# The last two expert blocks of a decoder step added by one-hot products, and their sums loaded onto x1 earlier

**Trace summary.** One profiled execution on the slowest core, in us unless ns is written; L12 is line 12 of the kernel. 1 busy time (PEld: TensorE's weight loads), 2 busy tenths in 40 slices (PEclk: granted clock), 3 DMA queues, 4 the chain that ended last, 5 costly groups with the idle time before them and its releaser, 6 DMA issues.

```text
span 1497.2 us, 24360 instructions
## 1 busy us (share of the span) xinstructions
PE 1444.5 (96%) x9408; PEld 1291.9 (86%) x9408; DVE 1014.4 (68%) x1288; ACT 770.8 (51%) x912; POOL 194.5 (13%) x104
## 2 busy tenths in 40 slices
PE   7999999999999999999998999999999999999993
PEld 7999999999999999999997478888888888888761
DVE  4246646757777787423025688888888888888767
ACT  4245545444434433311110167777888777777664
POOL 0000000000000000234330001211111222222030
PEclk9999999999999999999999999999999999999997
DMA  7321231322213312643545699999999999999999
GB/s 271 112 89 57 86 113 61 95 90 86 89 56 114 115 58 73 224 149 139 171 151 202 220 377 346 380 398 390 382 376 376 390 390 392 382 386 398 400 282 210
DMA packets 78877, 339.62 MB, mean 227 GB/s; under 512 B 12422, under 2 KB 23286, under 8 KB 50010
## 3 DMA queue, kind: packets, MB, share of 16 engines
q1 hardware_dynamic: 72482, 315.54, 56.0%
q0 software_dynamic: 6320, 23.00, 6.4%
HBM read 317.82 MB, written 40.73 MB: 239 GB/s over the span
## 4 chain that ended last, share of the span: by engine, by line
PE 85%; DVE 6%; DMA 4%; ACT 3%; issue 2%; POOL 0%; ACTq 0%; POOLq 0%; SPq 0%; DVEq 0%
PE BANK L1832 13%; PE BANK L1833 13%; PE BANK L1834 13%; PE BANK L2196 7%; PE BANK L2198 7%; PE BANK L2197 7%; PE BANK L2251 4%; PE BANK L2249 4%; PE BANK L2250 4%; PE BANK L2179 2%; PE BANK L2209 2%; DMA X<-y_rows 2%; PE BANK L1974 1%; PE BANK L1850 1%; PE BANK L2071 1%
## 5 line engine op out<-in xcount | busy, mean ns | idle before, releaser
L1832 PE MATMUL BANK<-XH,HI 128*128 128x260 f32 x1746 | 503.2, 288 | 1.9 <-DVE RT L1505 1.3
L1701 DVE TENSOR_TENSOR LOB<-RAWB,HIB 128x2048 fp32r<-128x2048 f32 x196 | 448.6, 2292 | 72.6 <-ACT HIB L1065 72.0
L1833 PE MATMUL BANK<-XL,HI 128*128 128x260 f32 x1746 | 495.6, 284 | 0.0
L1834 PE MATMUL BANK<-XH,LO 128*128 128x260 f32 x1746 | 495.1, 284 | 0.0
L1065 ACT ACTIVATE HIB<-RAWB 128x2048 fp32r<-128x2048 f32 x196 | 376.4, 1922 | 84.3 <-PE BANK L2198 69.1
L1832 PEld LDWEIGHTS BANK<-XH,HI 128*128 128x128 f32 x1746 | 331.6, 190 | 3.2 <-issue 2.3
L1833 PEld LDWEIGHTS BANK<-XL,HI 128*128 128x128 f32 x1746 | 331.4, 190 | 0.6
L1834 PEld LDWEIGHTS BANK<-XH,LO 128*128 128x128 f32 x1746 | 331.3, 190 | 0.0
L2196 PE MATMUL BANK<-HIB,XGH 128*128 128x512 f32 x512 | 201.7, 394 | 4.2 <-issue 2.9
L2198 PE MATMUL BANK<-LOB,XGH 128*128 128x512 f32 x512 | 200.1, 391 | 0.0
L2197 PE MATMUL BANK<-HIB,XGL 128*128 128x512 f32 x512 | 199.9, 390 | 0.0
(11 more groups left out here) (391 smaller groups left out, 1684.1 us busy)
## 6 DMA issues: line engine op xcount, KB each, us to landing
RAWB<-in_w_down SPq DMA_DIRECT2D x68, 1024.0 KB, 9.6
RAWB<-in_w_gate SPq DMA_DIRECT2D x67, 1024.0 KB, 8.8
RAWB<-in_w_up SPq DMA_DIRECT2D x67, 1024.0 KB, 7.9
RAW<-in_w_in SPq DMA_DIRECT2D x39, 1024.0 KB, 4.9
RAW<-in_w_out SPq DMA_DIRECT2D x16, 1024.0 KB, 6.2
Y<-in_xT SPq DMA_DIRECT2D x8, 520.0 KB, 9.2
RT<-in_xT SPq DMA_DIRECT2D x16, 260.0 KB, 6.0
y_rows<-NDIST SPq DMA_DIRECT2D x5, 832.0 KB
```

What stands on the lines that cost most here:

```text
L1701: dve.tensor_tensor(LOB[:, s, :], RAWB[:, r, :], HIB[:, s, :].bitcast(F32), ALU.subtract).then_inc(b_lo[s], 1)
L1832: pe.matmul(bank, hw[:, c, :], h, start=(c == 0), stop=False)
L1833: pe.matmul(bank, hw[:, c, :], l, start=False, stop=False)
L1834: ins = pe.matmul(bank, lw[:, c, :], h, start=False, stop=(c == KC - 1))
```

**Old kernel.**

| what | value |
|---|---|
| median of three runs | 1499.54 us (1497.37 to 1499.72) |
| the profiled execution, its own time | 1499.04 us |
| span of the profile | 1497.2 us |
| mean granted TensorE clock | 0.986 of full speed |
| TensorE matmuls (PE) busy | 1444.5 us, 96% |
| VectorE (DVE) busy | 1014.4 us, 68% |
| ScalarE (ACT) busy | 770.8 us, 51% |
| GpSimd (POOL) busy | 194.5 us, 13% |
| chain that ended last | PE 85%, DVE 6%, DMA 4%, ACT 3%, issue 2% |

**Computes.**

```python
def hier_moe(x, w_group, b_group, w_router, b_router, w_gate, w_up, w_down):
    ...
    h = jax.nn.silu(jnp.einsum('td,edf->tef', xf, w_gate)) * jnp.einsum('td,edf->tef', xf, w_up)
    y = jnp.einsum('tef,te,efd->td', h, gate.astype(h.dtype), w_down)

# in layer():
    x = layer_norm(ALPHA * x + mix, ln1_g[l], ln1_b[l])      # x1
    ffn = hier_moe(x, ...)
    x = layer_norm(ALPHA * x + ffn, ln2_g[l], ln2_b[l])      # the outputs yp, ys
```

**Patch.** The outputs of both last blocks stay in SBUF, each as a high part (`YAH`, `YBH`, written by ScalarE) and a low part (`YAL`, `YBL`, made by VectorE with `out_lo`), all in fp32r. Two sets of one-hot matrices, for `last` and for `nb`, are made during the last gate and up products, and each one-hot product of before (one fp32 matmul) becomes four fp32r matmuls that add up in one bank. The four scatters of block `last` and their index arithmetic are gone. The loads that add `y_rows` onto `X2` now wait for the scatter of the block before `last` only: the first two are issued then, the third and the fourth behind the second and the fourth column group of the down products of `last`.

```diff
@@ pool
             pool.wait_ge(b_yw, 16 * last)
-            passed(pool)
-            pool.tensor_copy(YIXC[:, :], YIX[:, bass.ds(last - 1, 1)]).then_inc(b_iy, 1)
-            pool.wait_ge(b_iy, last)
-            passed(pool)
-            for n in range(4):
-                ins = pool.tensor_scalar(YIX4[:, n:n + 1], YIXC[:, :], 4, n, ALU.mult, ALU.add)
-            ins.then_inc(b_iy, 1)
-            pool.wait_ge(b_iy, last + 1)
-            passed(pool)
-            for n in range(4):
-                pool.wait_ge(b_y, 4 * last - 1 + n)
-                passed(pool)
-                pool.indirect_dma_start(
-                    out=y_quarters, out_offset=bass.IndirectOffsetOnAxis(ap=YIX4[:, n:n + 1], axis=0),
-                    in_=YO[:, 512 * n:512 * n + 512], in_offset=None,
-                    bounds_check=last_quarter, oob_is_err=False, compute_op=ALU.add).then_inc(b_yw, 16)
-            in8 = "(g r) (c n) -> (r c) g n"
-            pool.wait_ge(b_yw, 16 * nb + 48)
             passed(pool)
             pool.wait_ge(s_y0, 1 + 16 * (NT + NF + 1))
             pool.wait_ge(b_xg, 16 * last)
             passed(pool)
             for i in range(NF):
+                if i >= 2:
+                    pool.wait_ge(b_used, 12 * last + 2 + 2 * i)
+                    passed(pool)
                 pool.dma_start(out=X2[:, i, :], in_=y_rows[128 * i:128 * i + 128, :], accum_op=ALU.add).then_inc(f_in[i], 16)
@@ act
             bhi(10, 0, last)
-            act.wait_ge(b_yw, 16 * last)
-            column_copy(0, 8, last)
+            column_copy(0, 8, last, YAH)
...
             bhi(2, 0, nb)
-            column_copy(0, 0, nb, YO2, LAST_DOWN_BANK)
+            act.wait_ge(b_yw, 16 * last)
+            column_copy(0, 0, nb, YBH, LAST_DOWN_BANK)
...
@@ dve
+            def owners(k, x):
+                i = k - 1
+                if k == 0:
+                    done(dve.tensor_copy(TOKF[:, x:x + 1], YIX[:, bass.ds(last - 1 + x, 1)]))
+                elif i < NF:
+                    ts(OWN[x][:, i, :], IOS[:, :], float(CAP + 128 * i), TOKF[:, x:x + 1], ALU.add, ALU.is_equal)
+                else:
+                    ins = ts(OWN8[x][:, :], IOS[:, 0:DB], float(CAP + SEQ), TOKF[:, x:x + 1], ALU.add, ALU.is_equal)
+                    if x == 1:
+                        ins.then_inc(f_add, 1)
+
+            def out_lo(n, j, lo, high, banks):
+                dve.wait_ge(b_y, 4 * j - 1 + n)
+                cols = slice(512 * n, 512 * n + 512)
+                dve.tensor_tensor(lo[:, cols], BANK[:, banks[n], :], high[:, cols].bitcast(F32), ALU.subtract).then_inc(b_xl, 1)
+
             h_lo(last - 1)
             for i in range(2, 10):
                 blo(i, 0, last)
+                for x in range(2):
+                    if 3 <= i < 3 + NF + 2:
+                        owners(i - 3, x)
...
-            for n in range(3):
+            for n in range(2):
                 blo(n, 0, nb)
-
-            blo(3, 0, nb)
-            done(dve.tensor_copy(TOKF[:, :], YIX[:, bass.ds(last, 1)]))
-            for i in range(NF):
-                ts(OWN[:, i, :], IOS[:, :], float(CAP + 128 * i), TOKF[:, 0:1], ALU.add, ALU.is_equal)
-            ts(OWN8[:, :], IOS[:, 0:DB], float(CAP + SEQ), TOKF[:, 0:1], ALU.add, ALU.is_equal).then_inc(f_add, 1)
+            for n in range(2):
+                out_lo(n, last, YAL, YAH, DOWN_BANK)
+                blo(2 + n, 0, nb)
+            for n in range(2, 4):
+                out_lo(n, last, YAL, YAH, DOWN_BANK)
+            for n in range(4):
+                out_lo(n, nb, YBL, YBH, LAST_DOWN_BANK)
@@ pe
+            def owned(bank, own, n):
+                cols = slice(512 * n, 512 * n + 512)
+                pe.matmul(bank, own[0], YAH[:, cols], start=True, stop=False)
+                pe.matmul(bank, own[0], YAL[:, cols], start=False, stop=False)
+                pe.matmul(bank, own[1], YBH[:, cols], start=False, stop=False)
+                pe.matmul(bank, own[1], YBL[:, cols], start=False, stop=True).then_inc(f_p, 1)
+
             pe.wait_ge(f_add, 1)
             for n in range(4):
-                pe.wait_ge(b_y, 4 * nb - 1 + n)
-                pe.matmul(BANK[:, last_bank(0, n), :], OWN[:, 0, :], YO2[:, 512 * n:512 * n + 512], start=True, stop=True).then_inc(f_p, 1)
+                pe.wait_ge(b_xl, 4 * nb + 5 + n)
+                owned(BANK[:, last_bank(0, n), :], [w[:, 0, :] for w in OWN], n)
...
```

More of the change, by code:

```diff
@@ L125, in build @@
     y_rows = nc.dram_tensor("y_rows", [T, D], F32, kind="Internal").ap()
-    y_quarters = y_rows.rearrange("t (c n) -> (t c) n", c=4)
     z_rows = nc.dram_tensor("z_rows", [DB, D], F32, kind="Internal").ap()
@@ L225, in build @@
     Z8 = sb("Z8", [DB, D], F32, O_RING + 57344)
-    YO2 = sb("YO2", [128, D], F32, O_M + 8192)
+    YAH = sb("YAH", [128, D], F32R, O_M + 8192)
+    YAL = sb("YAL", [128, D], F32R, O_M + 16384)
+    YBH = sb("YBH", [128, D], F32R, O_M + 24576)
+    YBL = sb("YBL", [128, D], F32R, O_M + 32768)
     HTH2 = sb("HTH2", [128, 4, 128], F32R, O_M)
     HTL2 = sb("HTL2", [128, 4, 128], F32R, O_M + 2048)
-    OWN = sb("OWN", [128, NF, 128], F32, O_M + 34816)
+    OWN = [sb(f"OWN{x}", [128, NF, 128], F32R, O_M + 4096 + 2048 * i) for i, x in enumerate("AB")]
     X2 = sb("X2", [128, NF, D], F32, O_PR)
@@ L235, in build @@
     W8 = sb("W8", [128, 2, 64], F32, O_8 + 1024)
-    OWN8 = sb("OWN8", [128, DB], F32, O_8 + 3584)
-    TOKF = sb("TOKF", [128, 1], F32, O_8 + 3648)
+    OWN8 = [sb(f"OWN8{x}", [128, DB], F32R, O_8 + 3584 + 32 * i) for i, x in enumerate("AB")]
+    TOKF = sb("TOKF", [128, 2], F32, O_8 + 3648)
     BANK = nc.alloc_psum_tensor("BANK", [128, 8, 512], F32)
@@ L431, in build @@
         YIXC = small("YIXC", [128, 1], I32)
-        YIX4 = small("YIX4", [128, 4], I32)
         EBC = small("EBC", [TT, MAXB + 1, 16])
@@ L750, in _ @@
             last_token = pool.to_reg(T - 1)
-            last_quarter = pool.to_reg(4 * T - 1)
             def gather(j, rows, into=XG):
@@ L796, in _ @@
                     scatter(j)
+            in8 = "(g r) (c n) -> (r c) g n"
             pool.wait_ge(b_yw, 16 * last)
-            passed(pool)
-            pool.tensor_copy(YIXC[:, :], YIX[:, bass.ds(last - 1, 1)]).then_inc(b_iy, 1)
-            pool.wait_ge(b_iy, last)
-            passed(pool)
-            for n in range(4):
-                ins = pool.tensor_scalar(YIX4[:, n:n + 1], YIXC[:, :], 4, n, ALU.mult, ALU.add)
-            ins.then_inc(b_iy, 1)
-            pool.wait_ge(b_iy, last + 1)
-            passed(pool)
-            for n in range(4):
-                pool.wait_ge(b_y, 4 * last - 1 + n)
-                passed(pool)
-                pool.indirect_dma_start(
-                    out=y_quarters, out_offset=bass.IndirectOffsetOnAxis(ap=YIX4[:, n:n + 1], axis=0),
-                    in_=YO[:, 512 * n:512 * n + 512], in_offset=None,
-                    bounds_check=last_quarter, oob_is_err=False, compute_op=ALU.add).then_inc(b_yw, 16)
-            in8 = "(g r) (c n) -> (r c) g n"
-            pool.wait_ge(b_yw, 16 * nb + 48)
             passed(pool)
@@ L832, in _ @@
                 pool.dma_start(out=o["yp"][128 * i:128 * i + 128, :], in_=YA[:, i, :], accum_op=ALU.add).then_inc(b_yw, 16)
-            pool.wait_ge(b_yw, 16 * nb + 48 + 16 * NACC)
+            pool.wait_ge(b_yw, 16 * last + 16 * NACC)
             passed(pool)
@@ L1140, in _ @@
             bhi(10, 0, last)
-            act.wait_ge(b_yw, 16 * last)
-            column_copy(0, 8, last)
+            column_copy(0, 8, last, YAH)
             bhi(11, 0, last)
-            column_copy(1, 9, last)
+            column_copy(1, 9, last, YAH)
             h_hi(last, HTH2)
             bhi(0, 0, nb)
-            column_copy(2, 10, last)
+            column_copy(2, 10, last, YAH)
             bhi(1, 0, nb)
-            column_copy(3, 11, last)
+            column_copy(3, 11, last, YAH)
             bhi(2, 0, nb)
-            column_copy(0, 0, nb, YO2, LAST_DOWN_BANK)
+            act.wait_ge(b_yw, 16 * last)
+            column_copy(0, 0, nb, YBH, LAST_DOWN_BANK)
             bhi(3, 0, nb)
             for n in range(1, 3):
-                column_copy(n, n, nb, YO2, LAST_DOWN_BANK)
+                column_copy(n, n, nb, YBH, LAST_DOWN_BANK)
             act.activation(MV2[:, 0, 3:4], EPS_LN2, ACT.Sqrt)
-            column_copy(3, 3, nb, YO2, LAST_DOWN_BANK)
+            column_copy(3, 3, nb, YBH, LAST_DOWN_BANK)
             def samples_copy(n):
@@ L2290, in _ @@
                 down_column(n, n, nb, HTH2, HTL2, LAST_DOWN_BANK)
+            def owned(bank, own, n):
[4 more added lines that the diff above has]
+                pe.matmul(bank, own[1], YBL[:, cols], start=False, stop=True).then_inc(f_p, 1)
             pe.wait_ge(f_add, 1)
             for n in range(4):
-                pe.wait_ge(b_y, 4 * nb - 1 + n)
-                pe.matmul(BANK[:, last_bank(0, n), :], OWN[:, 0, :], YO2[:, 512 * n:512 * n + 512], start=True, stop=True).then_inc(f_p, 1)
```

(6 more changed lines are left out.)

**Predicted.** The prediction took transfers, then VectorE, to bound the last 75 us: additions from 1453.8 end the span 12.8 us earlier, less some 3 us of hold-up, so 9.5 us less: 1490 us, between 1486 and 1496.

**Outcome.** Slower: a run takes 0.6% more time than it did.

The change made the kernel slower: 1509.11 us (median of eight runs, 1503.57 to 1516.0) against 1499.62 us before, a ratio of 1.006 with a 95% interval of 1.0034 to 1.0085. The profiled execution spans 1505.4 us, 8.2 us more than before. TensorE's busy time is 1450.1 us, its mean clock 0.983.

What follows compares the result with a forecast made beforehand.

Steps and rivals of the forecast that it cites:

- "some 3 us" for the collision: Last down products: two early loads among the weights and eight low parts on busy VectorE hold them up some 3 us.
- The rival that the prediction named (chance 0.04): Kernel's tail: early loads delay the weights, additions start at 1467, end 5 us later at 1505 us; slower, chance 0.04.
- three conditions: First two loads take 12 us from weights; other two delay norm's rows and last sums; TensorE's tail at half clock.
- the gain of 12.8 us: End of span: additions start at 1453.8 instead of 1461.91 and end at 1484.4 instead of 1497.2, before costs.
- VectorE's 29.8 us from its first addition: Tail: 35.3 us from VectorE's first addition to the span's end, 29.8 without its two later waits for loads.
- 0.8 us for additions that wait for products: First group of the tail: products every 0.9 us feed additions 0.6 us apart, costing 0.8 us more.
- The eight low parts on VectorE: Last down products: 5.5 us of new work on VectorE, 8.77 of 10 us busy, counted within the 3 us hold-up.

**Why the prediction was wrong.**

It forecast 1490 us, 9.5 us less than before; measured were 1509.11 us, a ratio of 1.006 (1.0034 to 1.0085).

**The main cause.** The loads that add y onto x1 are accumulating transfers, and the change starts them while the last down weights still arrive. Up to the split of the last weight tile they held the 16 transfer engines for 15.1 us, and that tile was split 15.2 us later than before; TensorE reached the one-hot products 16.4 us later (both counted from the same point, ScalarE's split of the last gate and up tile). The 1.2 us between the two fit TensorE's clock: it had stood idle 2.41 us for the last tile, computed its twelve products in 4.33 us instead of 2.72, and the clock granted from 1460 to 1470 was 0.83 of full speed, where it had been 1.00 before. With the loads alone put back behind the last weight, and all else of the change kept, TensorE's lateness was 0.06 us and the kernel took 1493.33 us, 0.9957 of before (0.9945 to 0.9969). So starting the loads beside the weights instead of behind them costs about 1% of the time (1.006 against 0.9957), and the rest of the change gains 0.4%.

**The step that failed: "some 3 us" for the collision.** The prediction had the pieces: full engines (share 1.05 while the weights load), weights that arrive shortly before their use, about 6 us per MB for such a load alone. It then booked only 3 us for two loads of 6 us, as if the weights had some 9 us of slack. Measured are 16.3 us in TensorE's arrival (1469.14 against 1452.86). The weights had little slack: with the loads put back behind them, the last tile landed 0.7 us before its split. So nearly every microsecond for which a load held the full engines made the last weight a microsecond late, and 3.15 MB of loads stood ahead of it, not 2 MB: the third load, issued at 1436.70, came in too. The price per MB was not too low: the loads held the engines 4.8 us per MB. The rival that the prediction named (chance 0.04) had additions from 1467 and an end at 1505 us; measured were 1470.58 and 1509.11. Of its three conditions only the first came true, loads that take their full time from the weights. VectorE did not wait for the last two loads, and TensorE's clock was full in the tail (granted clock 1.00 from 1470 to 1490); it was at half only before the tail (0.50 from 1448.3 to 1453.6). That its numbers came near is in part luck.

**The price of addition.** With plain loads of the same bytes at the same places (x1 left out) the engines were held 7.7 us instead of 15.1, TensorE was 8.0 us late, and the kernel took 1504.28 us, 1.0025 of before. Half of TensorE's lateness is that the loads add, half that they move at all. In time, against 0.9957 with the loads behind the weights, roughly two thirds of the loss stay with plain loads (1.0025 against 1.006; the intervals, 1.0011 to 1.0038 and 1.0034 to 1.0085, leave this loose).

**A second term that was mis-sized: the gain of 12.8 us.** It took VectorE's 29.8 us from its first addition as the tail, and 0.8 us for additions that wait for products, in the first group only. Before, TensorE computed eight of its twenty products while VectorE still waited for the loads; without that wait VectorE runs behind TensorE, which needs 18.0 us for its twenty products, 0.91 us each. After the change VectorE waited nine times for products, 2.8 us in all, and the last output store landed 3.6 us behind VectorE's last instruction, 2.6 before. The tail was 34.8 us from the first addition, and 36.3 us from TensorE's arrival (1469.14 to 1505.4), where before that was 44.3 us (1452.86 to 1497.2). The gain was thus 8.1 us, not 12.8 (less some 3 us that gave the 9.5), and 16.3 us of lateness less 8.1 us is the 8.2 us by which the span grew. With the loads left out altogether the kernel took 1493.03 us (0.9961, interval 0.994 to 0.9982), no better than with the loads behind the weights: within these intervals no run shows a gain that starting the loads early could have brought.

**What was right.** The scatters left the chain of waits, and VectorE's waits for x1 and y went to zero. Four fp32r products cost what one fp32 product did, 0.91 us against 0.90. The eight low parts on VectorE held up nothing: with the loads behind the weights TensorE reached the products 29.48 us behind ScalarE's split of the last gate and up tile, 29.42 before.

**A rival that the traces speak against.** After the change one issue of a down tile on SyncE lasted 11.22 us (0.54 us before), and the last tile was issued only at 1441.87. That late issue does not look like a cause of its own: with the loads cut into rows of 2 KB (1513.69 us, 1.0096 of before) the last tile was issued 9.0 us earlier, counted from the same split of ScalarE, and still took 31.56 us to land and was split 3.9 us later.

**Left open.** How the loads' delay splits between the first two and the third was not tried, and neither was why adding doubles a load's engine time.

**What to carry to other kernels.**

Before moving a transfer to an earlier place, ask whether the transfer engines are already full there and whether what they carry is awaited: then the time for which the moved transfer holds them comes back, here nearly in full (15.2 us for 15.1, 8.3 for 7.7), as lateness of the awaited one, and the price is engine time (share times length), not megabytes. An idle wait that is removed uncovers the next engine behind it; add up what that engine still has to do before the whole wait is booked as gain. A finer cut of the disturbing transfer changes the shares, but if it lets more of it in ahead of the awaited data, the time rises (1513.69 us against 1509.11 here). Before a share is read from a window, check that both queues had work in all of it.

**What the runs showed of the hardware.**

- An accumulating load of 8 KB rows cost twice a plain one: 15.1 us against 7.7 us of all 16 engines for the same 3.15 MB, 0.56 against 0.28 us per packet (432 and 433 packets).
- Two queues that both had work moved packet for packet, with rows of 2 KB on both (828 to 824) and with accumulating rows of 8 KB beside weight rows of 2 KB (194 to 201); the dearer packet then took the larger share, 69.0% against 40.6% and 87.4% against 15.0%.
- Cut into rows of 2 KB, the accumulating loads held the engines longer per MB: 5.5 us against 4.8 us in rows of 8 KB.
- While the accumulating loads held the engines, one issue of a weight tile on SyncE itself lasted 11.22 us (chain of waits after: start, us, what; 0.54 us before):

```profile
1430.39 11.22 SPq L695
```
